# Loading the inputs of the dense PEER mix by pairs of blocks instead of one by one

### Which function is being tuned?

```python
hid = jnp.einsum('td,ted->te', xb, u_tab[ids])            # 128 chosen experts of 16384 a token
act = gate * jax.nn.gelu(hid, approximate=False)
return jnp.einsum('te,ted->td', act, v_tab[ids])          # the mix
```

### Which lines change?

Two blocks are loaded by one DMA. v is laid out on the host once more, as `vp`, so that the two rows a partition takes from a pair of blocks lie side by side: 8 KB a partition in one run. `early` gets the layout pair, partition, block, value (3 KB runs), `gates` is read for two blocks at once (2 KB runs). All three rings hold three pairs. A place is free when both of its blocks are done, and both blocks wait for the pair's one arrival. The row tiles of the gather are 11 instead of 12. The matmuls and the work of VectorE and ScalarE are the same.

```diff
 class MixRows:
-    RING = 12
+    RING = 11

 class Turns:
-    AHEAD, RING_V, RING_G, RING_E = 2, 6, 4, 4
+    PAIR, RING = 2, 3
...
-    def load_gates(self, sp, m):
-        if m >= self.RING_G:
-            sp.wait_ge(self.gated, m - self.RING_G + 1)
-        if m % PIECE == 0:
-            sp.wait_ge(self.stored[m // PIECE], 16 * KEPT)
-        sp.dma_start(self.g[m % self.RING_G], self.gates[:, m:m + 1, :, :]).then_inc(self.load_g[m % self.RING_G], 16)
+    def load_gates(self, sp, j):
+        if j >= self.RING:
+            sp.wait_ge(self.gated, self.PAIR * (j - self.RING + 1))
+        if self.PAIR * j % PIECE == 0:
+            sp.wait_ge(self.stored[self.PAIR * j // PIECE], 16 * KEPT)
+        sp.dma_start(self.g[j % self.RING], self.gates[:, self.PAIR * j:self.PAIR * (j + 1), :]).then_inc(self.load_g[j % self.RING], 16)
...
-        if m >= self.RING_V:
-            sp.wait_ge(self.v_low, m - self.RING_V + 1)
-        sp.dma_start(self.v[m % self.RING_V], self.v_v[m]).then_inc(self.load_v[m % self.RING_V], 16)
+        if j >= self.RING:
+            sp.wait_ge(self.v_low, self.PAIR * (j - self.RING + 1))
+        sp.dma_start(self.v[j % self.RING], self.vp_tab[j]).then_inc(self.load_v[j % self.RING], 16)
...
-        if m >= self.RING_E:
-            sp.wait_ge(self.act_low, m - self.RING_E + 1)
-        sp.dma_start(self.ge[m % self.RING_E], self.early[m]).then_inc(self.load_e[m % self.RING_E], 16)
+        if j >= self.RING:
+            sp.wait_ge(self.act_low, self.PAIR * (j - self.RING + 1))
+        sp.dma_start(self.ge[j % self.RING], self.early[j]).then_inc(self.load_e[j % self.RING], 16)
...
+    def arrivals(self, m):
+        return 16 * (m // self.PAIR // self.RING + 1)
+    def await_values(self, eng, m):
+        eng.wait_ge(self.load_v[self.place(m)[0]], self.arrivals(m))
+    def value(self, m):
+        slot, half = self.place(m)
+        return self.v[slot][:, half, :]
...
 peer_front, SyncE, at the end of the stage:
-                for m in range(turns.RING_G):
-                    turns.load_gates(sp, m)
-                for m in range(turns.AHEAD):
-                    turns.load_early(sp, m)
-                    turns.load_values(sp, m)
+                turns.load_gates(sp, 0)
+                turns.load_early(sp, 0)
+                turns.load_values(sp, 0)
+                turns.load_gates(sp, 1)
...
-                    act.dma_start(early[n], gel[n % 2][:]).then_inc(kept[n % 2], 16)
+                    act.dma_start(early[n // 2, :, n % 2, :], gel[n % 2][:]).then_inc(kept[n % 2], 16)
...
-                    act.dma_start(gates[:, at, g:g + 1, :], grid[:, at, :].unsqueeze(2)).then_inc(turns.stored[p], 16)
+                    act.dma_start(gates[:, at, g * GRID:(g + 1) * GRID], grid[:, at, :]).then_inc(turns.stored[p], 16)
...
 peer_experts, SyncE:
-                for m in range(AHEAD, NKEYS + turns.RING_V):
-                    if turns.RING_G <= m < NKEYS:
-                        turns.load_gates(sp, m)
-                    if m < NKEYS:
-                        turns.load_early(sp, m)
-                        turns.load_values(sp, m)
+                for j in range(1, NKEYS // turns.PAIR):
+                    if j >= 2:
+                        turns.load_gates(sp, j)
+                    turns.load_early(sp, j)
+                    turns.load_values(sp, j)
...
+    vp = _np.ascontiguousarray(v[0].reshape(NKEYS // 2, 2, P, D).transpose(0, 2, 1, 3))
```

More of the change, by code:

```diff
@@ new lines, in __init__ @@
+    def __init__(self, nc, s, spare, vp_tab, gates, early):
+        self.nc, self.gates, self.early, self.vp_tab = nc, gates, early, vp_tab
+        two, at, cuts = self.PAIR, 0, {}
+        for name, n, width in (("v", 1, D), ("ge", 1, DENSE), ("g", 2, KEPT * GRID)):
+            cuts[name] = [spare[:, at + i * two * width:at + (i + 1) * two * width].rearrange("p (b n) -> p b n", b=two) for i in range(n)]
+            at += n * two * width
+        self.v, self.ge, self.g = cuts["v"], cuts["ge"], cuts["g"]
+        self.load_v, self.load_g, self.load_e = ([s.sem(f"load_{name}{i}") for i in range(self.RING)] for name in "vge")
@@ L1993, in __init__ @@
         self.v_low, self.gated, self.act_low = s.sem("v_low"), s.sem("gated"), s.sem("act_low")
         self.stored = [s.sem(f"stored{i}") for i in range(PIECES)]
-    SPARE = AHEAD * (D + DENSE) + RING_G * KEPT * GRID
+    SPARE = PAIR * (D + DENSE + 2 * KEPT * GRID)
     def widen(self, s):
-        self.v += [s.sb(f"v{i}", [P, D])[:] for i in range(self.AHEAD, self.RING_V)]
-        self.ge += [s.sb(f"ge{i}", [P, DENSE])[:] for i in range(self.AHEAD, self.RING_E)]
-    def load_gates(self, sp, m):
-        if m >= self.RING_G:
-            sp.wait_ge(self.gated, m - self.RING_G + 1)
-        if m % PIECE == 0:
-            sp.wait_ge(self.stored[m // PIECE], 16 * KEPT)
-        sp.dma_start(self.g[m % self.RING_G], self.gates[:, m:m + 1, :, :]).then_inc(self.load_g[m % self.RING_G], 16)
@@ L2010, in load_values @@
-    def load_values(self, sp, m):
-        if m >= self.RING_V:
-            sp.wait_ge(self.v_low, m - self.RING_V + 1)
-        sp.dma_start(self.v[m % self.RING_V], self.v_v[m]).then_inc(self.load_v[m % self.RING_V], 16)
-    def load_early(self, sp, m):
-        if m >= self.RING_E:
-            sp.wait_ge(self.act_low, m - self.RING_E + 1)
-        sp.dma_start(self.ge[m % self.RING_E], self.early[m]).then_inc(self.load_e[m % self.RING_E], 16)
+        two = self.PAIR
+        self.v += [s.sb(f"v{i}", [P, two, D])[:] for i in range(len(self.v), self.RING)]
@@ new lines, in widen, with place @@
+        self.ge += [s.sb(f"ge{i}", [P, two, DENSE])[:] for i in range(len(self.ge), self.RING)]
+        self.g += [s.sb(f"g{i}", [P, two, KEPT * GRID])[:] for i in range(len(self.g), self.RING)]
+    def arrivals(self, m):
+        return 16 * (m // self.PAIR // self.RING + 1)
+    def place(self, m):
+        return m // self.PAIR % self.RING, m % self.PAIR
+    def load_gates(self, sp, j):
[4 more added lines that the diff above has]
+        sp.dma_start(self.g[j % self.RING], self.gates[:, self.PAIR * j:self.PAIR * (j + 1), :]).then_inc(self.load_g[j % self.RING], 16)
@@ new lines, in load_values, with load_early @@
+    def load_values(self, sp, j):
+        if j >= self.RING:
+            sp.wait_ge(self.v_low, self.PAIR * (j - self.RING + 1))
+        sp.dma_start(self.v[j % self.RING], self.vp_tab[j]).then_inc(self.load_v[j % self.RING], 16)
+    def load_early(self, sp, j):
+        if j >= self.RING:
[3 more added lines that the diff above has]
+        eng.wait_ge(self.load_v[self.place(m)[0]], self.arrivals(m))
@@ new lines, in await_gates, with await_early, hidden, gate @@
+    def await_gates(self, eng, m):
+        eng.wait_ge(self.load_g[self.place(m)[0]], self.arrivals(m))
+    def await_early(self, eng, m):
+        eng.wait_ge(self.load_e[self.place(m)[0]], self.arrivals(m))
+    def value(self, m):
+        slot, half = self.place(m)
+        return self.v[slot][:, half, :]
+    def hidden(self, m):
+        slot, half = self.place(m)
+        return self.ge[slot][:, half, :]
+    def gate(self, m):
+        slot, half = self.place(m)
+        return self.g[slot][:, half, :]
@@ L2273, in peer_experts @@
 def peer_experts(nc, c, name, acc, turns, yard, v_tab, ids, weight):
-    VS, AHEAD = 3, turns.AHEAD
+    VS, AHEAD = 3, turns.PAIR
     grid = yard.rearrange("p (n t) -> p n t", t=GRID)
@@ L2320, in _ @@
                 for m in range(NKEYS):
-                    act.wait_ge(turns.load_v[m % turns.RING_V], 16 * (m // turns.RING_V + 1))
+                    turns.await_values(act, m)
                     if m >= VS:
                         act.wait_ge(summed, m - VS + 1)
-                    nc.scalar.copy(vh[m % VS][:], turns.v[m % turns.RING_V]).then_inc(v_high, 1)
+                    nc.scalar.copy(vh[m % VS][:], turns.value(m)).then_inc(v_high, 1)
                     act.wait_ge(turns.gated, m + 1)
-                    nc.scalar.copy(act_h[m % 4][:], turns.ge[m % turns.RING_E]).then_inc(act_high, 1)
+                    nc.scalar.copy(act_h[m % 4][:], turns.hidden(m)).then_inc(act_high, 1)
                     if m == AHEAD - 1:
@@ L2334, in weigh @@
                 def weigh(m):
[L2335 to L2339, removed]
+                    turns.await_early(dve, m)
+                    turns.await_gates(dve, m)
+                    ge = turns.hidden(m)
+                    nc.vector.tensor_tensor(ge[:, 0:KEPT * GRID], ge[:, 0:KEPT * GRID], turns.gate(m), ALU.mult)
                     nc.vector.tensor_tensor(ge[:, KEPT * GRID:], ge[:, KEPT * GRID:], grid[:, m, :], ALU.mult).then_inc(turns.gated, 1)
@@ L2343, in low @@
                     dve.wait_ge(act_high, m + 1)
-                    nc.vector.tensor_tensor(act_l[m % 4][:], turns.ge[m % turns.RING_E], f32(act_h[m % 4][:]), ALU.subtract).then_inc(turns.act_low, 1)
```

(17 more changed lines are left out.)

### What does the profiler show before the change?

One profiled execution on the slowest core, in us unless ns is written; L12 is line 12 of the kernel. 1 busy time (PEld: TensorE's weight loads), 2 busy tenths in 40 slices (PEclk: granted clock), 3 DMA queues, 4 the chain that ended last, 5 costly groups with the idle time before them and its releaser, 6 DMA issues. The chain is left out here.

```text
span 2366.1 us, 29857 instructions; the slowest of 8 cores (2331.4 to 2366.1 us)
## 1 busy us (share of the span) xinstructions
PE 2072.5 (88%) x10899; PEld 1762.4 (74%) x10899; DVE 1546.9 (65%) x3344; ACT 815.3 (34%) x1473; POOL 592.6 (25%) x412
## 2 busy tenths in 40 slices
PE   6999688878898999999999969999999976986775
PEld 5877488878788999999999957777777764565332
DVE  3540755543589987688688548787787874436854
ACT  2223233332223564465366323333333332310000
POOL 2441100013320132133023334342233401002440
PEclk8999899989899999999999989999999997965898
DMA  4330000011424789989988999999999948047996
GB/s 126 89 89 19 2 1 1 1 53 38 116 80 139 245 289 283 287 282 297 292 280 290 294 283 314 321 312 323 321 312 326 324 146 273 6 125 274 335 334 233
DMA packets 227713, 482.35 MB, mean 204 GB/s; under 512 B 19152, under 2 KB 149680, under 8 KB 219120
## 3 DMA queue, kind: packets, MB, share of 16 engines
q1 hardware_dynamic: 129488, 235.57, 31.5%
q0 software_dynamic: 46224, 201.87, 26.1%
q10 hardware_dynamic: 51856, 43.00, 5.9%
HBM read 436.07 MB, written 44.30 MB: 203 GB/s over the span
## 5 line engine op out<-in xcount | busy, mean ns | idle before, releaser
L1921 PE MATMUL p0f_block_ps<-p0f_hTh,p0f_block_h 128*128 128x384 f32 (+1 forms) x1152 | 404.0, 351 | 28.9 <-DVE p0f_block_l L1910 11.6
L1921 PE MATMUL p0f_block_ps<-p0f_hTl,p0f_block_h 128*128 128x384 f32 (+1 forms) x1152 | 395.6, 343 | 0.0
L1921 PE MATMUL p0f_block_ps<-p0f_hTh,p0f_block_l 128*128 128x384 f32 (+1 forms) x1152 | 395.5, 343 | 0.0
L1965 POOL DMA_INDIRECT p0e_v_rows<-in_v_dram,p0h_ids x128 | 195.9, 1530 | 345.6 <-DVE trunk_h L1973 324.5
L1941 POOL DMA_INDIRECT p0f_u_rows<-in_u_dram,p0h_ids x128 | 155.1, 1212 | 502.9 <-DVE p0f_u_rows L1948 423.4
L2314 PE MATMUL p0e_ops<-p0e_vh,p0e_acth 128*128 128x512 f32 x768 | 242.1, 397 | 39.7 <-DVE p0e_actl L2344 39.4
L1921 PEld LDWEIGHTS p0f_block_ps<-p0f_hTh,p0f_block_h 128*128 128x128 f32 x1152 | 219.3, 190 | 39.9 <-issue 20.5
L2314 PE MATMUL p0e_ops<-p0e_vl,p0e_acth 128*128 128x512 f32 x768 | 238.9, 392 | 0.0
L2314 PE MATMUL p0e_ops<-p0e_vh,p0e_actl 128*128 128x512 f32 x768 | 238.3, 392 | 0.0
L1921 PEld LDWEIGHTS p0f_block_ps<-p0f_hTh,p0f_block_l 128*128 128x128 f32 x1152 | 218.6, 190 | 5.2
L1921 PEld LDWEIGHTS p0f_block_ps<-p0f_hTl,p0f_block_h 128*128 128x128 f32 x1152 | 218.9, 190 | 4.6
(11 more groups left out here) (506 smaller groups left out, 3778.8 us busy)
## 6 DMA issues: line engine op xcount, KB each, us to landing
p0f_block<-in_uT_dram SPq DMA_DIRECT2D x128, 512.0 KB
p0e_v<-in_v_dram SPq DMA_DIRECT2D x84, 512.0 KB
early<-p0f_gel ACTq DMA_DIRECT2D x128, 192.0 KB
p0h_spare<-in_v_dram SPq DMA_DIRECT2D x44, 512.0 KB
gdnp_raw<-in_a_w_in_dram SPq DMA_DIRECT2D x16, 1024.0 KB, 6.0
gates<-p0h_yard ACTq DMA_DIRECT2D x32, 512.0 KB, 8.5
p0h_spare<-gates SPq DMA_DIRECT2D x128, 128.0 KB
p0h_spare<-early SPq DMA_DIRECT2D x64, 192.0 KB
```

Source lines behind the costliest of these rows:

```text
L1921: last = self.nc.tensor.matmul(self.bank[r % 2][:, 0:cols], w[:, k, :], x[:, k, 0:cols], start=(k == 0 and m == 0), stop=(k == KC - 1 and ...
L1965: self.nc.gpsimd.indirect_dma_start(self.rows[i % self.RING][:], None, self.v_tab, bass.IndirectOffsetOnAxis(ap=self.ids[:, i:i + 1], axis ...
```

### What were the times without the change?

| | us |
|---|---|
| time, median of 3 runs | 2528.36 |
| the three runs | 2530.35, 2528.36, 2390.93 |
| profiled execution, own time | 2367.82 |
| its span (core 0, the slowest) | 2366.1 |
| mix stage in it: first v cast to last matmul's start | 1372.3 to 1938.5 |
| TensorE busy, share of the span | 88% |
| VectorE busy | 65% |
| DMA engines, in the mix stage | 96% to 100% busy |

### What was expected?

The prediction took DMA engines together with TensorE to bound the mix stage. Its terms, 5 + 7 - 4, gave about 8 us less; from the median of 2528.36 it predicted 2518 us, range 2360 to 2535 us.

### What happened to the run time?

The edit saved 0.6% of the run time.

| | before | after |
|---|---|---|
| median of 9 runs each, us | 2392.21 | 2411.85 |
| the runs that the ratio counts, us | 2382.74 to 2397.00 | 2375.38 to 2378.47 |
| ratio | | 0.994, 95% interval 0.9915 to 0.9964 |
| profiled execution, own time, us | 2367.82 | 2378.47 |
| span of its slowest core, us | 2366.1 | 2376.7 |

Its 0.6% is about 14 us. The two profiled executions stand the other way round.

What follows compares the result with a forecast made beforehand.

Steps and rivals of the forecast that it cites:

- What bounds the stage: Mix stage: DMA engines bound it together with TensorE, so changing loads can give back no more than about 38 us.
- The rate of long runs: Load queue, mix stage: at the gather's 20.5 GB/s an engine it needs 1.5% less time, saving 5 us.
- The completion packets: Mix stage: some 2400 of 6681 packets under 512 bytes go, at a guessed 50 ns each, saving 7 us.
- A smoother start through more blocks under way: Start of mix stage: five to six blocks under way instead of four smooth it; no separate time given.
- Two blocks waiting for one another, 4 us: Start or end of mix stage: a pair's first block waits for both, costing about one block, 4 us.
- The eleventh row tile, nothing: Gather: eleven instead of twelve row tiles cost nothing while a gather is issued some 45 us ahead.
- The other side, bursts that starve TensorE: Mix stage: 1.6 MB pairs in bursts starve TensorE, clock falls, adding 50 us: about 2580 us; chance of slower 0.04.
- The level: Whole kernel: time before taken as the median 2528.36 us, its three runs spreading from 2390.93 to 2530.35 us.

### Why the direction was right, the size too small, and the level wrong

- **Main cause.** The gain comes from how a pair is loaded: in one transfer, in runs of 8, 3 and 2 KB a partition instead of 4, 1.5 and 1 KB. The whole change measured 0.994 of the time before (interval 0.9915 to 0.9964), and 0.991 and 0.994 when repeated. With each pair cut into two transfers with the short runs, and rings, waits and order kept, it measured 0.9987 (0.9954 to 1.0020), on the chip where the whole change measured 0.991 (0.9875 to 0.9946). The mix stage is held by the DMA engines, 98% busy before and after, and per engine and busy time eight cores' traces give 20.3 to 20.4 GB/s with short runs and 20.6 to 21.0 with long ones.
- **Run length or fewer transfers: run length is likelier, not shown.** With one transfer a pair but the short runs put back, the kernel measured 0.9988 (0.9971 to 1.0005) and 20.4 GB/s an engine. But the changed kernel wasn't run on that chip. And on that chip long runs for v alone raised the rate to 20.7 GB/s and measured 1.0004 (0.9989 to 1.0019), no gain. Long runs for early values and gates alone measured 0.9977 (0.9950 to 1.0005), on a third chip. What the long v runs add to the time is open.
- **Where the time is gained: only in part shown.** In the two repetitions the mix stage took 556 and 555 us, against 563.5 in the kernel before and 561 to 566 in the four others with short runs; in the first profile of the changed kernel it took 563.0. But the stage ahead of it took 3 to 11 us longer in all three. From that stage's first matmul to the mix's last, the changed kernel's profiles took 1334, 1321 and 1324 us (mean core), those of the five kernels with short runs 1321 to 1328 us. So no profile shows the net gain that the timed runs show.
- **What bounds the stage: right.** The forecast said that DMA bounds the mix stage with TensorE close behind, and that no more than 38 us could come back. About 14 us came back, and in 450 us of the stage ScalarE (mean of the eight cores) then waited 31 us for TensorE to release its tiles, where it had waited 15 us before.
- **The rate of long runs: mis-sized.** The forecast set the load queue with long runs to the gather's rate, 20.5 GB/s an engine, 5 us. But the gather moves 4 KB rows in every kernel, and its rate lay anywhere from 20.1 to 21.5 GB/s, so it was neither a measure of run length nor a ceiling. With long runs the load queue reached 20.8 to 21.1 GB/s, summed over the cores of three traces, from 20.4, and both queues together gained 1 to 3%, where the forecast allowed 1.5% on one queue, 0.9% of the engines' time. The Trainium skill, "DMA: Bandwidth & Descriptors", section "Why small descriptors are slow (HBM only)", names a fixed cost of about 3 cycles a packet beside one cycle for each 32 bytes. By that, an estimate from the page's figures, if each run is one packet: a v row of 4 KB would lose 2.3%, early values of 1.5 KB 6%, gates of 1 KB 9%, and doubling the runs would save about 1.3% of the stage's DMA time. The traces agree in direction and rough size: 1 to 3% more bytes per busy time.
- **The completion packets: not shown.** The forecast gave 7 us to 2400 fewer packets under 512 bytes, at a guess of 50 ns each. They did become fewer, 4222 from 6681. With as few of them but short runs, the kernel measured 0.9988 (0.9971 to 1.0005), which is 3 us at its middle and can't be told from none; no run shows the 50 ns.
- **A smoother start through more blocks under way: wrong.** Single blocks six deep measured 0.9983 (0.9950 to 1.0016), and the first 100 us of the mix, counted from each core's first matmul in it, held 352 matmuls in the changed kernel against 347 before (mean of eight cores). The engines were 98% busy from 1450 us on before the change, which leaves depth little to fill.
- **Two blocks waiting for one another, 4 us: not settled.** With each pair loaded in two transfers the mix stage took 566.3 us, with single blocks as deep 561.9 us. But these are single profiles, and those of the changed kernel differ by 8 us among themselves; in the time nothing is seen (0.9987 against 0.9983).
- **The eleventh row tile, nothing: right.** The kernel before with 11 row tiles measured 0.9966 with an interval that reaches 1.0001, 0.9989 on the mean core, and a mix stage of 563.3 against 563.5 us.
- **The other side, bursts that starve TensorE: didn't happen.** The waits for v halved in number and became longer (9.1 us at most, from 6.8), but from 1500 to 1900 us core 0 still made 411 to 443 matmuls in each 100 us, at a granted clock of 0.97 to 1.00.
- **The level: the step that failed.** The forecast took 2528.36 us, the median of three runs, as the time before, and came to 2518 us, 10 us less, where its own terms add up to 8. The runs stood at 2530, 2528 and 2391 us and the profiled execution at 2368 us, so the first two were the exceptions; over nine runs the median of before is 2392.21 us, and six of them lie between 2382.74 and 2397.00. A prediction of 2518 us was therefore some 140 us above the 2375 to 2378 us of the changed kernel's runs that the ratio counts, and above the kernel before as well. The terms' 8 us, 0.3%, stood against 14 us, interval 9 to 20 (1 - 0.9964 and 1 - 0.9915 of 2392).

### What carries over to other kernels?

Where the DMA engines are 98% busy, first ask whether anything can change how many bytes they carry per busy microsecond. More transfers under way didn't here. One transfer with longer runs on the partition did, by 1 to 3%, for data laid out anew; two short runs in one transfer left the rate at 20.4 GB/s an engine. And count on less in the time than in the rate: with 8 KB runs for v alone the rate rose and the time didn't fall. Before a forecast, hold every timed run against the profiled execution, and take the level from the runs that agree with it.

### What did the runs show of the hardware that wasn't expected?

- A v row pair of 8 KB is carried as one packet: 6796 packets of 8 KB or more in 450 us of core 0, and 22771 packets in the load queue in place of 45160.
- The two queues share the engines, and in this pair of kernels what one lost the other gained. With pairs in halves the load queue's rate fell to 19.77 GB/s an engine (eight cores) and the gather's rose to 21.12, where the kernel with 11 row tiles had 20.25 and 20.37. The rate of one queue alone is therefore no measure of a change; both together are.
- The front stage, which loads no v until its end, took longer in all four profiles of kernels with 8 KB runs of v: 757.7 to 763.8 us on the mean core, against 752.7 to 755.1 us in the six others. Its gather carries 18.8 to 19.3 GB/s an engine there, from 800 to 1350 us, against 19.4 to 19.6. Rows of the gather queue in this stretch, core 0 of the kernel before, then of the changed kernel:

```profile
q0 software_dynamic: 17670, 64.38, 37.9%
```

```profile
q0 software_dynamic: 17513, 63.78, 39.1%
```

Why that is so was not tried and stays open. Three of the four are the changed kernel's, and there the longer front stage offsets the shorter mix stage. It may hide some of the gain of long v runs, which would fit v alone measuring 1.0004; that is only an argument.
